# Moving the middle region of token tiles and mixw_hi 128 bytes up in SBUF

### Which function is being tuned?

```python
# block 1, pooling mixer: u in 4 groups of 1024 channels
y = jnp.einsum('bsgc,gcd->bsgd', pooled, w_group).reshape(B, S, W_A) * scale
y = y * jax.nn.silu(gate)
x = x + y @ w_out                                   # 4096 -> 2048
...
ckv = rmsnorm(x, kv_norm_g) @ kv_w_a                # 2048 -> 576
...
# block 2
mix = jnp.concatenate([out_a, out_b], axis=-1) @ w_out[l]   # out_a: window heads, out_b: selected heads
x = x + g1 * mix
h = rms_norm(x, norm_ffn[l]) * (1.0 + sc2) + sh2
x = x + g2 * conv_ffn(h, w_up[l], conv_w[l], conv_b[l], w_down[l])
```

### What was edited?

MID rises from 114880 to 115008, which is 128 bytes; H_AT, FAR and the weight ring stay. TMP_AT rises by 128 bytes, and the gap ahead of tmp grows from 16 to 48 floats, so that tmp, mixw_hi and everything allocated behind tmp in LOW (the table of constants, vec, ones, mod, cos, sin and the small vectors) rise by 128 bytes too. In bytes past a multiple of 512, MID and TMP_AT go from 192 to 320, where H_AT and FAR are at 320, and the weight ring at 128. No instruction is added or taken away.

```diff
-LOW, MOD_AT, W_AT, MID, H_AT, FAR = 16512, 73824, 82048, 114880, 147776, 181056
-TMP_AT = LOW + 4 * KD * TOK + 4 * RING * SLAB + 64
+LOW, MOD_AT, W_AT, MID, H_AT, FAR = 16512, 73824, 82048, 115008, 147776, 181056
+TMP_AT = LOW + 4 * KD * TOK + 4 * RING * SLAB + 192
...
         raw = [low(f"raw{s}", [P, SLAB]) for s in range(RING)]
-        low("tmp_gap", [P, 16])
+        low("tmp_gap", [P, 48])
         tmp = [low(f"tmp{s}", [P, 4, TOK]) for s in range(2)]
```

### What does the profiler show before the change?

One profiled execution on the slowest core, in us unless ns is written; L12 is line 12 of the kernel. 1 busy time (PEld: TensorE's weight loads), 2 busy tenths in 40 slices (PEclk: granted clock), 3 DMA queues, 4 the chain that ended last, 5 costly groups with the idle time before them and its releaser, 6 DMA issues.

```text
span 2084.3 us, 41240 instructions
## 1 busy us (share of the span) xinstructions
PE 2056.0 (99%) x17698; PEld 2026.0 (97%) x17698; DVE 1567.7 (75%) x2256; ACT 1030.7 (49%) x1339; POOL 15.4 (1%) x23
## 2 busy tenths in 40 slices
PE   8999999999999999998999999999999999999998
PEld 8999999999999999998999899999999999999998
DVE  7988788688677888877855687678876766666666
ACT  6444444444445466664457657554444444444444
POOL 1000000000000000000000000000000000000000
PEclk9999999999999999999999999999999999999999
DMA  8897888889675688658753754669876666666663
GB/s 271 288 353 279 290 305 304 267 280 326 220 270 164 235 283 297 220 177 297 236 168 106 195 175 133 205 205 319 320 219 193 195 193 193 190 198 193 193 192 122
DMA packets 248749, 483.01 MB, mean 232 GB/s; under 512 B 26347, under 2 KB 59735, under 8 KB 248311
## 3 DMA queue, kind: packets, MB, share of 16 engines
q1 hardware_dynamic: 247807, 480.16, 70.8%
q0 software_dynamic: 528, 0.15, 0.0%
q10 hardware_dynamic: 232, 0.06, 0.0%
HBM read 478.17 MB, written 8.44 MB: 233 GB/s over the span
## 4 chain that ended last, share of the span: by engine, by line
PE 96%; DVE 1%; DMA 1%; ACT 1%; issue 0%; SPq 0%; DVEq 0%; ACTq 0%
PE acc L1953 90%; PE side L1953 3%; PE sums L1953 2%; PE sums L2228 1%; DMA mod_raw<-in_w_mod 1%; DMA x_tok<-in_x 0%; DVE w_lo L1228 0%; DVE tmp L1283 0%; PE sums L2036 0%; DVE h_lo L1298 0%; ACT w_hi L660 0%; DVE mod_raw L1216 0%; ACT h_hi L744 0%; PE side L2552 0%; ACT m_prob L945 0%
## 5 line engine op out<-in xcount | busy, mean ns | idle before, releaser
L1228 DVE TENSOR_TENSOR w_lo<-raw,w_hi 128x1024 fp32r<-128x1024 f32 x681 | 830.6, 1228 | 410.5 <-ACT w_hi L660 403.7
L660 ACT ACTIVATE w_hi<-raw 128x1024 fp32r<-128x1024 f32 x681 | 718.4, 1059 | 828.7 <-PE acc L1953 714.1
L1953 PE MATMUL acc<-h_hi,w_hi 128*128 128x256 f32 x3166 | 752.1, 281 | 10.8 <-DVE xT L1358 6.9
L1953 PE MATMUL acc<-h_lo,w_hi 128*128 128x256 f32 x3166 | 744.3, 278 | 0.0
L1953 PEld LDWEIGHTS acc<-h_hi,w_hi 128*128 128x128 f32 x3166 | 596.8, 189 | 21.2 <-issue 12.9
L1953 PEld LDWEIGHTS acc<-h_lo,w_hi 128*128 128x128 f32 x3166 | 596.2, 189 | 0.1
L1953 PE MATMUL acc<-h_hi,w_lo 128*128 128x256 f32 x3166 | 431.2, 278 | 0.0
L1953 PEld LDWEIGHTS acc<-h_hi,w_lo 128*128 128x128 f32 x3166 | 394.1, 189 | 0.0
L1216 DVE SCALAR_TENSOR_TENSOR mod_raw<-mod_raw,silu_row 128x1024 f32<-128x1024 f32 x192 | 234.0, 1219 | 13.6 <-DMA mod_raw<-in_w_mod 13.6
L1953 PE MATMUL acc<-f_hi,w_hi 128*128 128x256 f32 x704 | 164.6, 277 | 0.0
L1953 PE MATMUL acc<-f_lo,w_hi 128*128 128x256 f32 x704 | 164.3, 276 | 0.0
(11 more groups left out here) (350 smaller groups left out, 2488.1 us busy)
## 6 DMA issues: line engine op xcount, KB each, us to landing
mod_raw<-in_w_mod SPq DMA_DIRECT2D x192, 512.0 KB, 6.3
raw<-in_w_up SPq DMA_DIRECT2D x176, 512.0 KB, 4.4
raw<-in_a_w_in SPq DMA_DIRECT2D x128, 512.0 KB, 5.1
raw<-in_w_down SPq DMA_DIRECT2D x88, 512.0 KB, 4.5
raw<-in_a_w_out SPq DMA_DIRECT2D x64, 512.0 KB, 5.2
raw<-in_w_in SPq DMA_DIRECT2D x52, 512.0 KB, 3.8
raw<-in_b_w_in SPq DMA_DIRECT2D x40, 512.0 KB, 4.9
raw<-in_a_w_group SPq DMA_DIRECT2D x32, 512.0 KB, 5.4
```

The lines of the kernel that those rows point to most:

```text
L660: last = act.activation(w_hi[s][:, :], raw[s][:, :], ACT.Copy)
L1228: last = dve.tensor_tensor(w_lo[s][:, :], raw[s][:, :], f32(w_hi[s][:, :]), ALU.subtract)
L1953: return pe.matmul(o, lhsT, rhs, start=start, stop=stop, skip_group_check=True)
```

### How long did it take before?

| what | value |
|---|---|
| time, median of 3 (lowest to highest) | 2084.82 us (2084.48 to 2086.28) |
| the profiled execution's time | 2086.05 us |
| its span | 2084.3 us |
| TensorE busy | 2056.0 us (99%) |
| VectorE busy | 1567.7 us (75%) |
| ScalarE busy | 1030.7 us (49%) |
| TensorE's mean granted clock | 0.992 |
| DMA, mean | 232 GB/s |

### What happened to the run time?

The edit hardly moved the run time (-0.15%).

The changed kernel takes 2082.56 us (median of 20 runs, 2080.03 to 2085.66); the kernel before, run beside it, takes 2085.31 us (20 runs, 2082.41 to 2090.28). The ratio is 0.9985, with a 95% interval of 0.9979 to 0.9992: 3.1 us off, between 1.7 and 4.4. The profiled execution of the changed kernel took 2082.98 us, with a span of 2081.2 us against 2084.3.

The account below looks back on a forecast made before the run. TensorE was taken to bound the kernel everywhere (96% of the chain of waits); 1.7 us from y_mid, 1.4 from mixw and 0.3 from hk_lo took 2084.8 down by 3.4 to 2081.4 us, range 2079.6 to 2084.6.

Parts of the forecast that it names:

- the pace of y: Output projection of the pool layer: y, the fourth group's tiles, at 112.6 ns per matmul against 117.1 for y_mid.
- mixw: Matmuls reading the window heads' output: 3.5 ns less on each of 384, in proportion to y_mid, 1.4 us.
- hk_lo: Key and value projection of the first block: 80 matmuls at about 4.5 ns less, 0.3 us.
- nothing elsewhere: Moved tmp, constants and FFN conv tiles shift VectorE's and ScalarE's accesses beside the h stretches; put at nothing.
- the main term: Third group of the pool layer's output projection: 384 y_mid matmuls at 4.5 ns less, 1.7 us.
- The main cause: Moving the middle region and mixw_hi from 192 to 320 bytes past a multiple of 512 gives the pace of y.
- the assumption behind the comparison of y_mid with y: Pool layer's output projection: apart from the tile's place, everything is alike for the third and fourth groups.
- "320 past a multiple of 512 is the good place": Tiles TensorE reads: y and h at 320 run at 112.6 and 113.0 ns per matmul, y_mid at 192 at 117.1.
- The other side of the forecast: FFN: moved conv, f_raw and tmp tiles cost 1 ns on each of 4,000 or so h and f matmuls, leaving 2085.4 us.

### Why the forecast of 3.4 us less came true, and where it was off

The forecast was 2081.4 us from 2084.8: the middle region's tiles would take the pace of y, 1.7 us from y_mid, 1.4 from mixw, 0.3 from hk_lo, and nothing elsewhere. Measured were 2082.56 us against 2085.31, 3.1 us less (a ratio of 0.9985, interval 0.9979 to 0.9992). The direction and the main term held. Of the other terms mixw was three times too large, hk_lo somewhat too large, and lat was left out. That the total came so near is in part luck: the moved tiles give 2.57 us in the trace, and the rest is made of differences, in short sums and in tiles that did not move, that also come and go where these tiles did not move: in the three traces with y_mid alone moved, the short sums and transposes cost 0.15 to 0.95 us less than before, and h and f between 0.4 less and 0.8 more.

**The main cause, shown.** The step was that tiles which begin 320 bytes past a multiple of 512, and not 192, are read at a faster pace. The 384 matmuls that read y_mid, the third pool group's tiles in the middle region, run at 113.3 ns from start to start after the change and at 117.8 before, 1.71 us in all, at a granted clock of 1.00 in both. That alone is over half of the 3.1. It comes from the place of the tile that TensorE reads. With y_mid alone 128 bytes higher the stretch ran at 113.3 ns; with everything moved but y_mid it ran at 117.8. It is the traces that show this: the time of the kernel with y_mid alone moved was 0.9992 of that before, and its interval, 0.9984 to 1.0001, just touches 1.

**Moving what VectorE and ScalarE use beside it changed nothing in this stretch.** That their accesses do not matter was the assumption behind the comparison of y_mid with y, the fourth group's tiles. It held as far as it was tried: with gate_a, csum and tmp, which VectorE and ScalarE use, moved without y_mid, the stretch stayed at 117.8 ns. The Trainium skill, in "SBUF — State Buffer", section "Who interferes with whom", says that TensorE has a read port for the moving operand and an independent one for the weight load, and that it never waits for another engine at SBUF. For the tiles that were moved this case agrees, with those 117.8 ns. What TensorE's read of y_mid runs against is not shown; that its own weight load is the other party is only a guess, as the weight ring stood at the same place in every run.

**"320 past a multiple of 512 is the good place" was too narrow.** With y_mid alone at four places past a multiple of 512, 192 and 448 ran at 117.8 ns, 64 and 320 at 113.3. Of these four it is the place within 256 bytes that counts, 192 slow and 64 fast.

**mixw was the step that failed in size.** The mixw tiles are the window heads' output, the low part in the middle region and the high part over tmp. The forecast took 3.5 ns for each of their 384 matmuls, 1.4 us, from the busy time per instruction of one group of them, in proportion to y_mid. Measured were 0.43 us. Before the change mixw did not run at 117.8 ns throughout. The small matmuls of the attention cut its stream into 15 blocks; 9 of them ran at 117.7 to 117.8 ns and 6 at 113.3 to 113.4, all from tiles at 192, a mean of 115.9. After it 3 blocks are still at 117.7 to 117.8 and the others at 113.5 to 114.3, a mean of 114.7. So the pace after a restart isn't fixed by the place alone. The two halves of mixw also belong together: with only the low half moved the stage cost 0.74 us more, with only the high half 0.35 more.

**hk_lo was somewhat too large, lat was missed.** hk_lo is the low part of the tiles that the key and value projection of the first block reads. With its high part, read in turn with it, it gave 0.19 us of the 0.3 forecast (80 matmuls at 4.5 ns would make 0.36). The lat tiles, read by the keys and values of the selected heads, were left out of the sum; they lie in the middle region too and gave 0.24 us: their matmuls with 256 columns went from a steady 117.8 ns to 114.2 on average.

**The rest.** The terms in moved tiles make 2.57 us, which lies in the measured interval of 1.7 to 4.4. The other side of the forecast, 1 ns more on each matmul of h and f (the FFN's input and hidden tiles) from the moved conv, f_raw and tmp tiles, did not come: h went from 114.3 to 114.2 ns on average, f from 113.6 to 113.7, which is what one trace differs from the next. Its price was also too low: the FFN has 4,224 matmuls of h and 2,112 of f, and not 4,000 together, so 1 ns on each would have cost 6.3 us. One thing stays open: the whole change without y_mid was measured at 0.9985 (interval 0.9976 to 0.9994), while its trace shows only 0.9 us in the moved tiles, a ratio of 0.9996. An effect of tmp's and the constants' place of about 1 us can be neither shown nor ruled out: moved alone, they gave 0.9993, interval 0.9984 to 1.0002.

### What carries over to other kernels?

Where TensorE reads one stationary piece and one moving tile per matmul without a pause, compare stretches that differ only in the moving tile's address; a pace that differs at the same clock and with the same neighbours may be repaired by moving the tile, here by 128 bytes for 3.8% of the stretch. Move tiles that are read in turn, such as a high and a low part, together: for mixw half the move was worse than none. And a forecast for a stage with other work between its matmuls should start from that stage's own paces, since the best that can be won there is its distance to the fast one (here 2.5 ns, not 3.5).

### What did the runs show of the hardware that was not expected?

Matmuls of one kind at the same addresses run at either of two paces, about 113.3 and 117.8 ns from start to start, and the pace can change at a stop in the stream. Here h are the tiles that the FFN's first product reads and f those of its second. Busy time by stretch (the window, then busy us and instructions of TensorE's matmuls, its weight loads, VectorE, ScalarE and GpSimd, the granted clock, and the DMA's share and rate), of the kernel before, in a part of the FFN where only h is read:

```profile
1526.00:1538.00 12.00, 12.00 (x108) 12.00 (x108) 5.93 (x5) 5.18 (x5) 0.00 (x0) 1.00 0.70 201
```

and of the kernel after, first the same window and then the next stretch of h:

```profile
1526.00:1538.00 12.00, 12.00 (x104) 12.00 (x103) 5.26 (x5) 4.54 (x5) 0.00 (x0) 1.00 0.62 181
1546.00:1558.00 12.00, 12.00 (x108) 12.00 (x108) 9.54 (x16) 5.22 (x6) 0.00 (x0) 1.00 0.53 172
```

108 matmuls against 104 in 12 us, at a granted clock of 1.00 each time. The slow stretch begins in the timeline of the kernel after, where the weight load had waited 0.15 us for VectorE to empty a PSUM buffer (start, duration, engine and instruction, idle time before):

```profile
1512.54 1.07 PE L1953 MATMUL acc<-f_hi,w_lo 128*128 128x256 f32 x8
...
1513.57 0.19 PEld L1953 LDWEIGHTS acc<-f_hi,w_hi 128*128 128x128 f32 x1 [0.15 <-DVE ff_sum L1907]
1513.57 0.38 PE L1953 MATMUL acc<-f_hi,w_hi 128*128 128x256 f32 x1
...
1513.91 0.28 PE L1953 MATMUL acc<-f_hi,w_hi 128*128 128x256 f32 x1
...
1514.02 0.28 PE L1953 MATMUL acc<-f_lo,w_hi 128*128 128x256 f32 x1
...
1514.14 0.28 PE L1953 MATMUL acc<-f_hi,w_hi 128*128 128x256 f32 x1
1514.26 0.28 PE L1953 MATMUL acc<-f_lo,w_hi 128*128 128x256 f32 x1
```

From there the matmuls of f and then of h start 117.8 ns apart, with no further wait, until the stream comes to the tail of h, which begins 32 bytes further on. The tile h_hi_tail of the kernel after, between 1535 and 1550 us (durations in ns, first and last start in us):

```profile
L1953 PE MATMUL acc<-h_hi_tail,w_hi x8: 277/281/285, 1539.1 to 1540.8; 128*128 128x256 f32 x8
L1953 PE MATMUL acc<-h_hi_tail,w_lo x8: 277/280/285, 1541.0 to 1541.8; 128*128 128x256 f32 x8
```

Behind it h is back at 113.3 ns, as the window from 1546 us shows. So this slow patch, once entered, lasted until the moving tile's place changed, some 215 matmuls and 0.9 us dearer than in the profile of the kernel before. A stop stands at the same point in all eight traces (two starts 0.16 us or more apart). In five of them, the kernel before among them, the pace was back at 113.3 ns within five matmuls; in the other three it stayed at 117.8 for the whole patch. What decides between the two is not shown.

The tail's own matmuls, at 352 and 96 bytes past a multiple of 512, are slow in every trace, 118.1 to 118.2 ns on average, whichever pace h had before them. No run moved the tail. An estimate from these figures: 1,302 such matmuls at 4.8 ns each are 6.2 us, twice what this change gained; whether slow patches would then run on past it was not tried. About a fifth of the h matmuls outside the tail run in slow patches (21% in the trace before, 16 to 21% in the seven others), and a difference of two percentage points of the 9,300 h matmuls counted is 0.8 us. This may be part of why the runs of one kernel spread over several us (5.6 us over 20 runs of the kernel after); that wasn't tried. With y_mid at 192 or 448 bytes past a multiple of 512 its whole stretch was slow in all four traces, and at 64 or 320 fast in all four: in that unbroken stretch the place decided. In h (at 320 and 64) and in mixw (at 192) the same place allowed both paces.
